# The first half of the out projection in two passes over its token tiles

### Which function is being tuned?

```python
merged = gate_rw * (y_rw @ w_branch_rw[l]) + gate_mla * (y_mla @ w_branch_mla[l])
x = x + merged @ w_out[l]
h2 = rmsnorm(x, ffn_norm_g[l])
x = x + hier_moe(h2, moe_w_group[l], moe_b_group[l], moe_w_router[l], moe_b_router[l],
                 moe_w_gu[l], moe_w_down[l])
return rmsnorm(x, final_norm_g)
```

### What was edited?

In the first half (`h == 0`) the loops over tile and contraction step are exchanged in part. A first pass goes over the four tiles with steps 0 to 6 and leaves four banks open; a second pass goes over the same tiles with step 7 alone, and closes each bank. Ahead of each step of tile 0 TensorE waits for that step's part, in place of one wait for the last part in front of all. The second half keeps its order. The number of matmuls, their operands and the banks are the same.

```diff
             for h in range(2):
                 wv = halves(OUTJ(h))
                 e.wait_ge(*a_half["w", OUTJ(h), 3072])
-                if h == 0:
-                    e.wait_ge(*a_half["m", 7])
-                for i in range(NT):
-                    bk = bank(e, ("ou", h, i), v_ou, ("x", h, i))
-                    for k in range(8):
+                for i, ks in [(i, ks) for ks in ((range(7), (7,)) if h == 0 else (range(8),)) for i in range(NT)]:
+                    bk = held("ou", h, i) if ks[0] else bank(e, ("ou", h, i), v_ou, ("x", h, i))
+                    for k in ks:
+                        if h == 0 and i == 0:
+                            e.wait_ge(*a_half["m", k])
                         t = mm3(e, bk, [k3(a)[:, k, i * P:(i + 1) * P] for a in (MH[1], ML[1])],
                                 [k3(a)[:, k, :] for a in wv], k == 0, k == 7)
-                    t.then_inc(*p_ou.up("ou", h, i))
+                    if ks[-1] == 7:
+                        t.then_inc(*p_ou.up("ou", h, i))
                     if h and i:
                         p_hn_turn(e, i - 1)
                         if i > 1:
```

### What did one profiled run look like?

One profiled execution on the slowest core, in us unless ns is written; L12 is line 12 of the kernel. 1 busy time (PEld: TensorE's weight loads), 2 busy tenths in 40 slices (PEclk: granted clock), 3 DMA queues, 4 the chain that ended last, 5 costly groups with the idle time before them and its releaser, 6 DMA issues. The chain is left out here.

```text
span 2259.7 us, 29226 instructions
## 1 busy us (share of the span) xinstructions
PE 2032.8 (90%) x12216; PEld 1427.8 (63%) x12216; DVE 1044.4 (46%) x1913; ACT 620.6 (27%) x1180; POOL 101.0 (4%) x119
## 2 busy tenths in 40 slices
PE   8989999999999899999999898877999999677773
PEld 4466688888854674888888676666666677322331
DVE  2276554446345764554463565564254344411113
ACT  1165222223221662222232333332153121000001
POOL 0000000000000000000000000111000000011102
PEclk9999999999999999999999999999999999688996
DMA  8100245323222100332222311000111234699994
GB/s 277 55 21 1 75 163 209 138 86 111 66 103 87 35 1 1 118 106 93 94 104 74 112 66 50 3 3 23 38 56 38 79 108 171 248 372 394 385 381 180
DMA packets 147157, 266.85 MB, mean 118 GB/s; under 512 B 8871, under 2 KB 71694, under 8 KB 146702
## 3 DMA queue, kind: packets, MB, share of 16 engines
q1 hardware_dynamic: 140686, 250.24, 31.4%
q0 software_dynamic: 5760, 12.59, 1.6%
q10 hardware_dynamic: 576, 2.10, 0.2%
HBM read 258.61 MB, written 27.26 MB: 127 GB/s over the span
## 5 line engine op out<-in xcount | busy, mean ns | idle before, releaser
L237 PE MATMUL ps<-arena 64*64 64x64 f32 (+11 forms) x6448 | 880.5, 356 | 125.1 <-DMA arena<-in_moe_w_gu 47.6
L237 PEld LDWEIGHTS ps<-arena 64*64 64x64 f32 (+3 forms) x6448 | 467.3, 153 | 500.8 <-issue 376.3
L247 PE MATMUL ps<-arena 128*128 128x128 f32 (+3 forms) x1182 | 163.6, 284 | 47.3 <-DVE arena L859 17.2
L395 DVE TENSOR_SCALAR arena<-arena 128x1024 int32<-128x1024 int32 (+1 forms) x204 | 138.1, 677 | 144.4 <-PE ps L243 83.3
L247 PEld LDWEIGHTS ps<-arena 128*128 128x128 f32 (+3 forms) x1182 | 134.9, 145 | 96.0 <-issue 48.8
L241 PE MATMUL ps<-HTr,WH0r 128*128 128x512 f32 (+1 forms) x448 | 169.8, 379 | 1.2 <-ACT T16r L1046 1.2
L241 PE MATMUL ps<-HTr,WH1r 128*128 128x512 f32 (+1 forms) x448 | 169.8, 379 | 1.2 <-ACT T16r L1046 1.2
L402 ACT ACTIVATE WH0r<-arena 128x1024 fp32r<-128x1024 f32 x86 | 91.5, 1063 | 214.1 <-DVE slot2r L398 92.3
L243 PE MATMUL ps<-T16r,WH0r 128*128 128x512 f32 (+1 forms) x384 | 144.1, 375 | 0.0
L243 PE MATMUL ps<-T16r,WH1r 128*128 128x512 f32 (+1 forms) x384 | 144.1, 375 | 0.0
L402 ACT ACTIVATE WH1r<-arena 128x1024 fp32r<-128x1024 f32 x82 | 87.2, 1064 | 197.1 <-DVE slot0r L398 106.1
(11 more groups left out here) (371 smaller groups left out, 2813.9 us busy)
## 6 DMA issues: line engine op xcount, KB each, us to landing
arena<-in_moe_w_gu SPq DMA_DIRECT2D x32, 2048.0 KB, 17.2
arena<-in_w_gate_up SPq DMA_DIRECT2D x44, 1024.0 KB, 7.0
arena<-in_moe_w_down SPq DMA_DIRECT2D x32, 1024.0 KB, 15.7
arena<-in_w_down SPq DMA_DIRECT2D x8, 2048.0 KB, 7.8
arena<-in_w_in SPq DMA_DIRECT2D x7, 2048.0 KB, 8.5
arena<-in_w_in SPq DMA_DIRECT2D x9, 1024.0 KB, 5.5
arena<-in_w_o SPq DMA_DIRECT2D x4, 2048.0 KB, 7.9
arena<-in_w_down SPq DMA_DIRECT2D x4, 1536.0 KB, 6.6
```

Source lines behind the costliest of these rows:

```text
L237: return e.matmul(o, l, r, start=start, stop=stop, skip_group_check=True)
L247: return e.transpose(o, i, ident[0:n, 0:n])
L395: e.tensor_scalar(h.bitcast(I32), raw.bitcast(I32), -4096, None, ALU.bitwise_and).then_inc(*v_half.up(*name, "mask"))
```

### What were the times without the change?

| | before |
|---|---|
| median of 3 runs | 2256.4 us |
| profiled execution: time, span | 2261.5 us, 2259.7 us |
| TensorE matmuls busy | 2032.8 us (90%) |
| VectorE, ScalarE, GpSimd busy | 1044.4, 620.6, 101.0 us |
| granted TensorE clock, mean | 0.959 of full speed |
| HBM traffic over the span | 127 GB/s |

### What was expected?

TensorE was taken to bound the kernel where the change acts; closing the gap and its clock dip gives 6.3 us, less 0.1 to 0.3 for waits, so 6.0 less: 2250.4 us, range 2247.5 to 2254.

### What happened to the run time?

Run time stayed within half a per cent, down by 0.27%.

| | before | after |
|---|---|---|
| median | 2259.78 us (22 runs, 2254.5 to 2265.61) | 2254.01 us (22 runs, 2247.27 to 2257.54) |
| ratio | | 0.9973, 95% interval 0.9964 to 0.9981 |
| profiled execution: time, span | 2261.5, 2259.7 us | 2247.27, 2245.5 us |

The kernel became 0.27% faster: 5.8 us by the medians, 6.1 us by the ratio (0.0027 x 2259.8). The two profiled executions are 14.2 us apart, more than twice that, so the first thing to read is which part of the 14.2 belongs to the change.

The account below looks back on a forecast made before the run.

Parts of the forecast that it names:

- The size of the gain: Start of the out projection: without a gap 96 matmuls end at 1885.8 in place of 1892.1, 6.3 us earlier.
- the added waits: First half of the out projection: the waits added may cost 0.1 to 0.3 us.
- The standstill: Between last gate matmul and first out matmul: TensorE stands still 4.49 us for the last part; the change fills it.
- What fills the gap: First pass: 84 matmuls need only the first seven parts and last 19.6 us; the last part is ready 15 us early.
- The low clock behind the standstill: First nine out matmuls: 3.72 us where 2.10 is expected, clock 0.57; without the standstill no dip, worth 1.62 us.
- What comes behind: Second half, norm, router, first expert blocks: one chain from TensorE; the experts' stage begins earlier and its end moves along.
- The feared loss of the whole gain to colliding loads: Experts: weight stream sets the end, earlier loads collide with the rows' gather, about 2256.5 us; chance of within 0.2% 0.26.
- The time itself: Whole kernel: 2250.4 us, 6.0 less, range 2247.5 to 2254; chance of faster by over 0.2% 0.70.

Follow-up runs that it names:

- the longer second half: 84 matmuls with a thrown-away sum added to the kernel after, ahead of the second half's first tile; 2271.53 us median, ratio to before 1.0064.

### Why was the prediction right, and where it missed?

The main cause of the measured 0.27% is that TensorE no longer stands still between the last gate sum and the out projection. Before, it waited 4.49 us for the last of eight parts of the gated sum, and then ran nine matmuls in 3.72 us that take 2.10 us at the full clock. After the change the first out matmul follows the last gate matmul by 0.23 us. From that gate matmul to the second half's first matmul the kernel took 28.9 us before and 22.4 us after, 6.5 us less; the total fell by 6.1 us by the ratio.

Point by point:

- **The size of the gain.** It was put at 6.3 us, less 0.1 to 0.3 for the added waits, so 6.0. The stretch gained 6.5, the total 6.1. The added waits cost nothing that the trace shows: the matmuls of tile 0 start 0.23 us apart across them. The other 0.2 us is the pace of one execution, 0.231 us for each matmul where 0.233 was reckoned; the same two passes in a kernel with more work behind them took 22.6 us, at 0.233. The interval of the total is 4.3 to 8.1 us, so that 6.0 and 6.1 meet so closely is in part luck.
- **The standstill.** Waiting only for the part that each step needs removes it. With those waits alone, tile after tile in the old order, the kernel took 2254.47 us against 2258.94 (ratio 0.9977, interval 0.9964 to 0.9990), and the stretch 22.6 us. With the two passes alone, behind one wait for the last part, it took 2257.32 us (ratio 0.9994, interval 0.9982 to 1.0006), the stretch 28.7 us, and the standstill was 4.49 us again.
- **What fills the gap.** The prediction let the whole first pass of 84 matmuls cover it, 15 us to spare. That is true (the last part was ready at 1860.39, and wanted at 1875.2), but it is more than is needed, which the prediction did not say: the 21 matmuls of the first tile alone covered it in the kernel with the new waits and the old order, though with only 0.1 us to spare (the last part was ready at 1865.06, and the weight load that reads it started at 1865.17). The pass order is a margin and not the source of the gain. One reading was off without effect: the seventh part was copied by 1856.86, which is 6.35 us ahead of the last gate matmul at 1863.21, not 6.6.
- **The low clock behind the standstill.** It was counted at 1.62 us as something that goes with the gap. With 18 throwaway matmuls in the gap, and the real ones still waiting for the last part, the stretch was 27.3 us, 1.6 less than before, no row of nine slow matmuls followed, and the granted clock stayed at 1.00. In the times this is too small to see (ratio 1.0002, interval 0.9992 to 1.0012).
- **What comes behind.** The forecast held that second half, router and experts begin earlier as a whole, though the DMA engines are full in the experts. From the second half's first matmul to the end it was 367.6 us before and 367.5 after. With 84 matmuls (19.5 us) added ahead of the second half the kernel took 2271.53 us, 1.0064 of before (interval 1.0041 to 1.0086), where full passing on gives 1.0059; the experts kept their DMA share and traffic. The feared loss of the whole gain to colliding loads did not come. A small loss isn't excluded: over six single executions this stretch varied by 3.4 us (the 19.5 taken off), and the interval of the total reaches down to 4.3 us of the 6.5.
- **The time itself.** 2250.4 us was forecast and 2254.01 measured, which is the very upper end of the range of 2247.5 to 2254. The step that missed is the base: the gain was taken off a median of three runs of before, 2256.4 us, and over 22 runs before has 2259.78, 3.4 us more (over 29 others 2258.94). The mechanism was right, and the range was drawn around a base that was taken as firmer than three runs make it.

In the timeline of before the granted clock is 0.50, which is 1.2 GHz, for some 3 us behind the standstill, and the matmuls there start 0.43 us apart:

```profile
1868.85 0.63 PE L243 MATMUL ps<-WH1r,MHr 128*128 128x512 f32 x1
1869.28 0.63 PE L241 MATMUL ps<-slot0r,MHr 128*128 128x512 f32 x1
1869.70 0.63 PE L242 MATMUL ps<-WH1r,MLr 128*128 128x512 f32 x1
```

The Trainium skill, "TensorE: Matmul & The Clock Gate", section "Wait — 56ns, not 53.3ns?", states 426.7 ns from start to start for 512 columns at the low clock, and the trace agrees (0.42 to 0.43 us). At the full clock the same section states 215.7 ns; here, with new weights loaded for each matmul, it is 0.231 to 0.233 us in every kernel, and the measured figure is the one used.

### What carries over to other kernels?

Where a sum runs over parts that are made one after the other, wait for each part at the step that needs it, and not for the last in front of all: here that was worth 0.27% with not one matmul saved. Count first how much work the earlier parts give; if one output tile covers the making of the last part, the loop order need not change, and a second pass only buys margin (here 15 us in place of 0.1). Price a standstill of TensorE with what follows it: here 4.5 us of waiting cost 6.1 to 6.5 us.

### What did the runs show of the hardware that was not expected?

The clock did not fall during the standstill, but about when TensorE started again. The granted clock in windows of the kernel before:

```profile
1865.50:1867.50 2.00, 0.00 (x0) 0.00 (x0) 1.87 (x5) 0.13 (x1) 0.00 (x0) 1.00 0.95 338
1868.00:1868.20 0.20, 0.10 (x1) 0.14 (x2) 0.00 (x0) 0.00 (x0) 0.00 (x0) 1.00 0.89 369
1868.20:1868.40 0.20, 0.20 (x1) 0.16 (x2) 0.00 (x0) 0.00 (x0) 0.00 (x0) 0.94 1.04 430
1868.40:1868.60 0.20, 0.20 (x2) 0.18 (x1) 0.00 (x0) 0.00 (x0) 0.00 (x0) 0.50 1.14 471
1869.00:1870.00 1.00, 1.00 (x4) 0.81 (x3) 0.00 (x0) 0.00 (x0) 0.00 (x0) 0.50 1.07 438
1871.80:1872.00 0.20, 0.20 (x2) 0.18 (x1) 0.15 (x1) 0.00 (x0) 0.00 (x0) 1.00 1.03 379
```

The columns are the window, its length, the busy time of TensorE's matmuls, its weight loads, VectorE, ScalarE and GpSimd, then the granted clock, the DMA share and GB/s. The clock is 1.00 while TensorE does nothing, still 1.00 at its first matmul (1868.10), and 0.50 from 0.3 us behind that on: the price of the wait shows up behind it, on work that looks innocent.

The second surprise is how much of the spread of the total arises ahead of the change. The start of the last gate matmul varies from 1855.6 to 1864.1 us over the six profiled runs, 8.5 us, though all six kernels run the same program up to there; the stretch that the change touches repeats to 0.2 us among kernels of the same kind (28.9 and 28.7; 22.4, 22.6 and 22.6). The two latest runs have a granted clock of 0.96 between 1340 and 1720 us, the two earliest 0.98. That this clock is what makes the difference was not tried; it goes with it in these four, and another run at 0.96 (the longer second half, 1859.7) lies between. The single runs agree with it: of 29 runs of the kernel before, the nine with a mean granted clock of 0.960 took 2257.96 to 2263.07 us, and the two with 0.966 took 2249.87 and 2250.16. A difference of two single profiles of this kernel, such as the 14.2 us here, can't be read as the effect of a change without such a split.
